# Delta mixers: the triangular inverse grown by fours, X turned from its transpose, beta taken in as the gram is read, and products in two banks in turn

## The diff under test

The inverse now grows by a factor of four in each of three levels, after a first step from 1 to 2. In a level, MS is formed as before, and the new blocks come from three products in a row (Horner's scheme, MS' being MS taken as the stationary operand): X1 = XT - MS' XT, then X2 = XT - MS' X1, and the new XT = XT - MS' X2. X is no longer carried along by a product of its own but turned from XT at the start of a level, and ScalarE copies it. Beta no longer scales k ahead of the gram and v ahead of the solve; it enters as a per-partition scalar where VectorE reads the gram out of PSUM, so the spread no longer carries it. The solve takes two PSUM units in turn instead of three, and the product beside it alternates between the other two. The first spread of a half, the head norms, the merges and the first turn of the gated output are placed elsewhere in the order, and blocks are stored head by head. Constants of rope and masks are laid out in another order so that a later buffer has its room. The number of beside pieces stays 48 in each mixer. The core of the diff:

```diff
-        same = (i[:, None] // (2 * b)) == (i[None, :] // (2 * b))
-        c[f"mg{n}"] = (same & ((i[:, None] // b) % 2 == 0) & ((i[None, :] // b) % 2 == 1)).astype(f)
+    for n, (b, wide) in enumerate(((1, 2), (2, 8), (8, 32), (32, 128))):
+        same = (i[:, None] // wide) == (i[None, :] // wide)
+        c[f"mg{n}"] = (same & (i[:, None] // b < i[None, :] // b)).astype(f)
 ...
+        def gate_spread_pe(pe, l, n, slot):
+            pe.wait_ge(ab_bc, l * GH + n + 1)
+            acc = take_unit(pe, f"sp{l}{n}", slot)
+            b = bc[n % 2]
+            pe.matmul(acc[:, 0:T], b[:, 0, :], triu_ones, start=True, stop=False)
+            pe.matmul(acc[:, P:T], b[:, 1, :], triu, start=False, stop=True).then_inc(tick(psum_full), 1)
+
+        def gram_pe(pe, l, n, slot):
+            acc = take_unit(pe, f"gr{l}{n}", slot)
+            k, q = cv[:, 8 + n, :], cv[:, n, :]
+            pe.matmul(acc[:, 0:T], k[:, 0:P], k, start=True, stop=True)
+            pe.matmul(acc[:, T:384], k[:, P:T], k[:, P:T], start=True, stop=True)
+            pe.matmul(acc[:, 512:768], k[:, 0:P], q, start=True, stop=True)
+            pe.matmul(acc[:, 768:896], k[:, P:T], q[:, P:T], start=True, stop=True).then_inc(tick(psum_full), 1)
+
 ...
             if half == 0:
+                gate_spread_pe(pe, l, 0, a)
+                beside_next(pe, l)
                 pe.wait_ge(qk_norm, 4 * l + 4)
-            h0 = half * HALF
-            spread(h0)
             for n in range(h0, h0 + HALF):
+                if n > h0 or half == 1:
+                    beside_next(pe, l)
                 if n + 1 < h0 + HALF:
-                    spread(n + 1)
-                gram(n)
-                for _ in range(1 if n < h0 + CHAIN_BESIDE else 2):
-                    beside_next(pe, l)
-            for _ in range(4):
-                beside_next(pe, l)
 ...
-            for lev in range(1, 7):
-                pe.wait_ge(c_out, 7 * s + lev + 1)
-                pe.wait_ge(x_out, 13 * s + 2 * lev)
-                acc = take_unit(pe, f"m{lev}{l}{half}")
-                for i in range(8):
-                    mm = pe.matmul(acc[:, i * P:(i + 1) * P], CT[:, i, :], X[:, i, :], start=True, stop=True)
+                    gate_spread_pe(pe, l, n + 1, a)
+                gram_pe(pe, l, n, b)
+            beside_next(pe, l)
 ...
+            def turn_x(lev):
+                acc = take_unit(pe, f"t{lev}{l}{half}", next(slots))
+                for g in range(2):
+                    if lev == 0:
+                        pe.wait_ge(xt_out, 11 * s + 1 + g)
+                    elif g == 0:
+                        pe.wait_ge(xt_out, 11 * s + 2 + 3 * lev)
+                    for i in range(4 * g, 4 * g + 4):
+                        mm = pe.transpose(acc[:, i * P:(i + 1) * P], XT[:, i, :], ident)
 ...
                 mm.then_inc(tick(psum_full), 1)
                 beside_next(pe, l)
-                pe.wait_ge(m_out, 6 * s + lev)
-                if lev < 6:
-                    acc = take_unit(pe, f"p{lev}{l}{half}")
-                    for i in range(8):
-                        mm = pe.matmul(acc[:, i * P:(i + 1) * P], XT[:, i, :], MS[:, i, :], start=True, stop=True)
-                    mm.then_inc(tick(psum_full), 1)
-                acc = take_unit(pe, f"q{lev}{l}{half}")
+
+            def times(unit, left, right):
+                acc = take_unit(pe, unit, next(slots))
                 for i in range(8):
-                    mm = pe.matmul(acc[:, i * P:(i + 1) * P], MS[:, i, :], XT[:, i, :], start=True, stop=True)
+                    mm = pe.matmul(acc[:, i * P:(i + 1) * P], left[:, i, :], right[:, i, :], start=True, stop=True)
                 mm.then_inc(tick(psum_full), 1)
                 beside_next(pe, l)
 ...
+            turn_x(0)
+            for lev in range(1, LEVELS + 1):
+                pe.wait_ge(c_out, 8 * s + 2 * lev + 2)
+                pe.wait_ge(x_out, LEVELS * s + lev)
+                times(f"m{lev}{l}{half}", CT, X)
+                pe.wait_ge(m_out, LEVELS * s + lev)
+                times(f"q1{lev}{l}{half}", MS, XT)
+                for j in (2, 3):
+                    pe.wait_ge(xt_out, 11 * s + 2 + 3 * (lev - 1) + j - 1)
+                    times(f"q{j}{lev}{l}{half}", MS, X)
+                if lev < LEVELS:
+                    turn_x(lev)
 ...
+            heads_times(f"u2{l}{half}", lambda i: XT[:, 2 * i + 1, :], vb[:, 1, c])
+            if half == 0:
+                beside_next(pe, l)
+            else:
+                pe.wait_ge(gdn_lo, l + 1)
+                turn_half_pe(pe, f"ogdn{l}", o_gdn, 0, BESIDE_SLOT[4])
             pe.wait_ge(u_out, 2 * s + 2)
-            acc = take_unit(pe, f"o{l}{half}")
+            if half == 0:
+                gate_spread_pe(pe, l, HALF, b)
+            acc = take_unit(pe, f"o{l}{half}", next(slots))
 ...
+            def masked(n):
+                unit = f"gr{l}{n}"
+                acc = full(dve, unit)
 ...
+                    for t, c in enumerate((slice(0, T), slice(T, 384))):
+                        i_ = dve.scalar_tensor_tensor(dst[:, n - h0, c], acc[:, 512 * k + c.start:512 * k + c.stop],
+                                                      gbeta[:, n, 2 + t:3 + t], mask[:, c], ALU.mult, ALU.mult)
+                    i_.then_inc(tick(a_out), 1)
+                free(unit)
+
 ...
                     decay(n + 1)
-                if n == HALF:
+                masked(n)
+            for g in range(2):
+                c = slice(4 * g, 4 * g + 4)
+                dve.wait_ge(c_out, 8 * s + 1 + g)
+                dve.tensor_tensor(XT[:, c, :], ident.unsqueeze(1).broadcast_to([P, 4, P]), CT[:, c, :],
+                                  ALU.subtract).then_inc(tick(xt_out), 1)
 ...
-            dve.wait_ge(c_out, 7 * s + 1)
-            idb = ident.unsqueeze(1).broadcast_to([P, 8, P])
 ...
-                    unit = f"p{lev}{l}{half}"
+                    merge_dve(dve, l, "ret", 1)
+                if (half, lev) == (0, 3):
+                    merge_dve(dve, l, "ret", 0)
+                for j in (1, 2, 3):
+                    unit = f"q{j}{lev}{l}{half}"
                     acc = full(dve, unit)
-                    i_ = dve.tensor_tensor(xf, xf, acc[:, :], ALU.subtract)
-                    i_.then_inc(tick(x_out), 1)
+                    dve.tensor_tensor(xtf if j == 3 else xf, xtf, acc[:, :], ALU.subtract).then_inc(tick(xt_out), 1)
                     free(unit)
-                unit = f"q{lev}{l}{half}"
-                acc = full(dve, unit)
-                i_ = dve.tensor_tensor(xtf, xtf, acc[:, :], ALU.subtract)
-                i_.then_inc(tick(x_out), 1)
-                free(unit)
 ...
+                pool.tensor_copy(bc[n % 2], gbeta[:, n, 0:2].unsqueeze(2).broadcast_to([P, 2, P])).then_inc(tick(ab_bc), 1)
 ...
+                for lev in range(LEVELS + 1):
+                    m = col(f"mg{lev}").unsqueeze(1).unsqueeze(1).broadcast_to([P, 2, 2, P])
+                    for g in range(2):
 ...
+                        a = AT[:, 2 * g:2 * g + 2, :].rearrange("p n (b c) -> p n b c", c=P)[:, :, 0:3:2, :]
+                        c = CT[:, 4 * g:4 * g + 4, :].rearrange("p (n b) c -> p n b c", b=2)
+                        pool.tensor_tensor(c, a, m, ALU.mult).then_inc(tick(c_out), 1)
 ...
-                pool.wait_ge(a_out, 2 * (l * GH + h0 + HALF))
-                for lev in range(7):
-                    if lev == 1:
-                        pool.wait_ge(x_out, 13 * s + 1)
-                    if lev >= 2:
-                        pool.wait_ge(m_out, 6 * s + lev - 1)
-                    m = col(f"mg{lev}").unsqueeze(1).broadcast_to([P, HALF, P])
-                    pool.tensor_tensor(CT[:, 0:HALF, :], AT[:, :, 0:P], m, ALU.mult)
-                    pool.tensor_tensor(CT[:, HALF:8, :], AT[:, :, T:384], m, ALU.mult).then_inc(tick(c_out), 1)
 ...
+            def copied(unit, dst, done):
+                act.activation(dst, full(act, unit)[:, 0:dst.shape[1]], ACT.Copy).then_inc(tick(done), 1)
+                free(unit)
 ...
+            for lev in range(1, LEVELS + 1):
+                copied(f"t{lev - 1}{l}{half}", X.rearrange("p n c -> p (n c)"), x_out)
+                copied(f"m{lev}{l}{half}", MS.rearrange("p n c -> p (n c)"), m_out)
```

More of the change, by code:

```diff
@@ L64, in shape_constants @@
         c[f"ret{h}"] = (np.concatenate([dg, off, dg], 1) * P ** -0.5).astype(f)
-    for n in range(7):
-        b = 1 << n
-        same = (i[:, None] // (2 * b)) == (i[None, :] // (2 * b))
-        c[f"mg{n}"] = (same & ((i[:, None] // b) % 2 == 0) & ((i[None, :] // b) % 2 == 1)).astype(f)
+    for n, (b, wide) in enumerate(((1, 2), (2, 8), (8, 32), (32, 128))):
+        same = (i[:, None] // wide) == (i[None, :] // wide)
+        c[f"mg{n}"] = (same & (i[:, None] // b < i[None, :] // b)).astype(f)
+    half = 64
+    fr = (np.float32(10000.0) ** (-np.arange(half, dtype=f) / np.float32(half))).astype(f)
```

(127 more changed lines are left out.)

73 lines of the change are left out of this document (23 added, 50 removed).

## The program it belongs to

```python
def gated_delta_rule(q, k, v, g, beta):
    # S_t = a_t (I - b_t k_t k_t^T) S_(t-1) + b_t k_t v_t^T, o_t = S_t^T q_t
    ...
    kb = kc * bc
    a_mat = jnp.einsum("bhnid,bhnjd->bhnij", kb, kc) * jnp.where(strict, decay_incl, 0.0)
    lhs = jnp.eye(CHUNK, dtype=jnp.float32) + a_mat
    u = lax.linalg.triangular_solve(lhs, vc * bc, left_side=True, lower=True, unit_diagonal=True)
    w = lax.linalg.triangular_solve(lhs, kb * jnp.exp(gc)[..., None], ...)
    qk = jnp.einsum("bhnid,bhnjd->bhnij", qc, kc) * decay_incl
    ...
def mixer_block(...):
    ...
    o = gated_delta_rule(q, k, v, g, beta)
    o = o * lax.rsqrt(jnp.mean(o * o, axis=-1, keepdims=True) + EPS) * gdn_gn.astype(f32)
    y_gdn = (o.reshape(B, T, GDN_V).astype(h.dtype) * jax.nn.silu(gz)) @ w_br_gdn
    merged = jax.nn.sigmoid(mg_ret) * y_ret + jax.nn.sigmoid(mg_gdn) * y_gdn
    return h + merged @ w_out
```

## Where the time went without the edit

| | |
|---|---|
| time, median of 3 (lowest, highest) | 2591.7 us (2591.3, 2592.32) |
| profiled execution (timed by its span, from its first to its last instruction) | 2588.6 us |
| TensorE (PE) busy | 2500.9 us, 97% |
| VectorE (DVE) busy | 1352.0 us, 52% |
| ScalarE (ACT) busy | 568.5 us, 22% |
| GpSimd (POOL) busy | 168.2 us, 6% |
| chain that ended last, by engine | PE 81%, DVE 6%, issue 6%, DMA 3%, ACT 3% |
| first mixer's solve, by the timeline | about 223 to 404 us |

### Its profile

How to read it: one execution, slowest core, us unless ns; L and a number is a source line. 1 busy time by engine, 2 the same in 40 slices (tenths; PEclk the granted TensorE clock), 3 DMA queues, 4 the chain that set the end, 5 groups by cost and what they waited for, 6 DMA issues and landing times.

```text
span 2588.6 us, 40927 instructions
## 1 busy us (share of the span) xinstructions
PE 2500.9 (97%) x17894; PEld 1998.8 (77%) x17894; DVE 1352.0 (52%) x1891; ACT 568.5 (22%) x931; POOL 168.2 (6%) x151
## 2 busy tenths in 40 slices
PE   8999999999999999999999899999999999989998
PEld 5787888999968788985333335958999978958998
DVE  4674323599467733222122112675599676774455
ACT  1263110110112721102222222231210212222111
POOL 0002220000000022100000000000000011020000
PEclk9999999999999999999999999999999999999999
DMA  7433123688444422116999997342598343433441
GB/s 263 163 131 109 55 66 130 235 335 316 151 146 147 147 82 70 66 65 213 358 370 348 354 363 255 114 148 96 213 339 318 117 163 131 149 112 122 169 158 74
DMA packets 230514, 476.42 MB, mean 184 GB/s; under 512 B 14273, under 2 KB 44609, under 8 KB 230209
## 3 DMA queue, kind: packets, MB, share of 16 engines
q1 hardware_dynamic: 229760, 472.28, 51.8%
q10 hardware_dynamic: 576, 1.52, 0.2%
HBM read 472.70 MB, written 1.05 MB: 183 GB/s over the span
## 4 chain that ended last, share of the span: by engine, by line
PE 81%; DVE 6%; issue 6%; DMA 3%; ACT 3%; SPq 2%; POOL 1%; DVEq 0%; ACTq 0%; POOLq 0%
PE ps L518 17%; PE ps L1827 16%; PE ps L2370 10%; PE ps L591 9%; PE ps L583 8%; PE ps L2005 7%; PE ps L1245 2%; PE ps L1256 2%; SPq L3572 2%; PE ps L1252 1%; DMA ring<-in_exp_w_up 1%; PE ps L2336 1%; PE ps L2669 1%; DVE work L1500 1%; PE ps L2417 0%
## 5 line engine op out<-in xcount | busy, mean ns | idle before, releaser
L518 PE MATMUL ps<-xu,ring 128*128 128x256 f32 x1792 | 410.5, 384 | 22.8 <-issue 9.3
L518 PEld LDWEIGHTS ps<-xu,ring 128*128 128x128 f32 x1792 | 338.8, 193 | 69.0 <-issue 21.9
L591 PEld LDWEIGHTS ps<-xu,ring 128*128 128x128 f32 x2336 | 266.6, 193 | 7.6 <-issue 6.2
L591 PE MATMUL ps<-xu,ring 128*128 128x128 f32 x2336 | 268.9, 276 | 2.6 <-ACT xu L969 2.3
L1827 PE MATMUL ps<-xu,work 128*128 128x128 f32 x2112 | 238.8, 275 | 0.0
L1827 PEld LDWEIGHTS ps<-xu,work 128*128 128x128 f32 x2112 | 237.3, 192 | 0.0
L583 PE MATMUL ps<-ring,xu 128*128 128x512 f32 x520 | 231.0, 601 | 1.3 <-DVE ring L676 1.3
L583 PEld LDWEIGHTS ps<-ring,xu 128*128 128x128 f32 x520 | 99.0, 192 | 122.1 <-issue 117.9
L2370 PE MATMUL ps<-ring,work 128*32 128x512 f32 (+1 forms) x1776 | 183.6, 562 | 8.7 <-ACT ring L2441 6.1
L1827 PE MATMUL ps<-xu,ring 128*128 128x128 f32 x1584 | 181.4, 276 | 2.6 <-ACT xu L969 1.9
L1827 PEld LDWEIGHTS ps<-xu,ring 128*128 128x128 f32 x1584 | 179.0, 192 | 4.5 <-issue 3.8
(11 more groups left out here) (481 smaller groups left out, 3384.0 us busy)
## 6 DMA issues: line engine op xcount, KB each, us to landing
ring<-in_w_in SPq DMA_DIRECT2D x71, 1024.0 KB, 5.1
work<-in_ada_w SPq DMA_DIRECT2D x48, 1024.0 KB, 10.8
ring<-in_attn_w_in SPq DMA_DIRECT2D x36, 1024.0 KB, 5.2
ring<-in_ffn_w_in SPq DMA_DIRECT2D x32, 1024.0 KB, 7.6
ring<-in_exp_w_down SPq DMA_DIRECT2D x112, 256.0 KB, 4.9
ring<-in_exp_w_gate SPq DMA_DIRECT2D x88, 256.0 KB, 4.7
ring<-in_ffn_w_out SPq DMA_DIRECT2D x22, 1024.0 KB, 8.4
ring<-in_exp_w_up SPq DMA_DIRECT2D x80, 256.0 KB, 4.8
```

Of the source, the lines that this page charges most:

```text
L518: mm = pe.matmul(acc[:, m * T:(m + 1) * T], w[:, k, m * P:(m + 1) * P], src[:, half * 4 + k, :], start=(half == 0 and k == 0 and m % 2 == ...
L591: mm = pe.matmul(acc[:, m * P:(m + 1) * P], w[:, k, m * P:(m + 1) * P], x[:, k, :], start=(start and m == 0 and k == 0), stop=True, skip_g ...
```

## Timing with the edit

The edit saved 2.5% of the run time.

| | before | after |
|---|---|---|
| time, median of 4 (lowest, highest) | 2592.01 us (2591.3, 2592.37) | 2527.28 us (2524.75, 2532.66) |
| ratio, 95% interval | | 0.9752 (0.9738 to 0.9766) |
| span of the profiled execution | 2588.6 us | 2526.6 us (that execution was timed at 2528.46 us) |
| first solve, second solve | 198.67, 200.35 us | 170.28, 169.01 us |
| both solves; all the rest of the span | 399.0; 2189.6 us | 339.3; 2187.3 us |

The change took 64.7 us off the median and 62.0 us off the profiled span. A "solve" is read from the timeline, in every run alike: from the start of the mixer's first spread to the start of the second turn of its gated output (212.52 to 411.19 us before, 213.16 to 383.44 us after, in the first mixer; the 223 to 404 us given for it above were too narrow). The two solves hold 59.7 of the 62.0 us.

The account below looks back on a forecast made before the run. TensorE was taken to set the pace in the two delta mixers, so removed products come off the end: 28.6 + 7.1 + 14 - 3 = 47 us less, giving 2545 us, range 2531 to 2561.

Parts of the forecast that it names:

- Products of the inverse: Inverse, four halves: 12 sets of products instead of 17, three sets of turns instead of one, saving 28.6 us.
- Beta out of the spread: Spreads of both delta mixers: two 128-column products fewer per head, 32 at 0.22 us each, saving 7.1 us.
- Subtractions not wholly covered: Inverse levels: three waits for VectorE, each just covered by a gate product piece; 3 us allowed where 36 subtractions are not.
- Waits around the inverse: TensorE's idle stretches and lower clock: earlier spreads and gram not awaiting beta close about half, 7 us per mixer, 14 both.
- Two units in turn as a danger: Two banks stop TensorE running ahead; 36 subtractions and 24 copies each show about 0.9 us: about 2600 us, slower 0.02.

## Looking back

### Why the forecast fell short

The forecast was 47 us less, at 2545 us, in a range of 2531 to 2561; the kernel took 2527.3 us, 64.7 us less and below the range. The direction and the largest term held; the term for the waits around the inverse was too small by 10 us.

**The main cause.** The kernel is faster first of all because TensorE, which has no idle time through the inverse, has fewer products to do: in each of four halves five sets of 1.78 us less and two sets of turns of 0.87 us more, 28.6 us in all. With the old inverse put back into the new kernel the two solves (the whole stretch of each mixer from its first spread to the second turn of its gated output) took 31.3 us more, and with 16 sets of products added (28.5 us by their length) they took 28.6 us more. The second cause is nearly as large: the solves are 59.7 us shorter, the products taken away make 35.7 of that, and the other 24.0 us are time in which TensorE no longer waits, or no longer runs at half clock, around the inverse. Its idle time in the two solves fell from 23.1 to 7.0 us, and three stretches at the lower clock went, 1.7 us each; 2.8 us of the 24.0 are not placed.

**Products of the inverse, 28.6 us: held.** The set lasted 1.78 us and the turn 0.87 us in the kernel after as before.

**Beta out of the spread, 7.1 us: held for the most part.** With beta put back into the spread, alone, the two solves took 5.9 us more (345.1 against 339.3), as two kinds of pauses shrank by 1.2 us. In a kernel where most other work stood at its old places, the same edit made 7.2 us (362.0 against 354.8).

**Subtractions not wholly covered, 3 us against: did not occur.** A level waits for VectorE three times, and the forecast took 1.22 us of subtraction under 1.73 us of gate product to be "just covered", and then charged 3 us for it without a wait that showed it. The trace after shows every product at its full spacing and no idle time.

**Waits around the inverse, "close about half: 7 us for each mixer, 14 for both": this step failed.** They closed by 24.0 us. It was called the loosest term, and four things were wrong with it. Its 7 us are not half of what it listed: the three stretches of idle time add up to 7.7 us, and the lower clock in one of them (0.93 over 26 us) to 1.8 us, so half would have been 4.7 us, and all of it for both mixers 19 us, still less than went. It was drawn from three windows of the first mixer and left out the 2.96 us at the end of the solve, where a sigmoid stood ahead of the copy that TensorE needed. It saw one drop of the clock, while the second mixer of the kernel before had a second one behind that last pause (0.83 over 10 us, 1.7 us lost). And the share was a guess, where the order of instructions told which waits would go: the head norm's power leaves GpSimd's order ahead of the spread's copy, and the gate product no longer waits for its unit at the first turn.

What closed them is shown in part. With the norm, the spreads, the turns and the gate products put back to their old places, and nothing else, the two solves took 15.5 us more; with the norm alone put back they took 3.2 us more. The other 8.4 us were already gone in a kernel that had the new inverse but those old places and beta in the spread: its solves took 362.0 us, 37.0 less than before, against 28.6 us of products. Its trace has 5.3 us less of pauses ahead of the first turn, 1.8 us less at the ends, where ScalarE now copies ahead of the sigmoid, and one stretch at the lower clock less; which edit closed the pause ahead of the turn stays open. With the new places kept, the old inverse brought back only 2.7 us beyond its products; with the old places it was not run.

**Two units in turn as a danger: not so.** It was the strongest way to slower, at 2600 us, with 0.9 us for each subtraction and copy. No set of products waits for its unit in the inverse of the trace after.

**Outside the solves** nothing was forecast. The profiled spans differ there by 2.3 us and the medians by about 5; with the same work this part varied by 7 us between the profiles, so no cause is claimed. The solves alone would have brought the time to 2532.3 us, just inside the range; these 5 us took it below.

### What to carry to other kernels

Where one engine is busy without a break, price a change by its instructions and their spacing: here added sets of products cost what their length said to 0.1 us in 28. Around such a stretch, go through the waits one by one and ask of each what stands ahead of its releaser in the other engine's order, above all small steps such as a norm's power or a sigmoid that no one waits for yet; do not take a share of them. Go through the whole stage, to its last hand-over, and keep a piece of independent work for that one too.

### What had not been expected of the hardware

A short pause of TensorE can cost more than itself. After 2.28 us of idle time between the halves, in both mixers, and after 2.96 us at the end of the second solve, the granted clock of the kernel before fell from 2.4 to 1.2 GHz for a while (0.83 over 10 us in the windows), but after the same 2.96 us in the first mixer it did not:

```profile
401.00:411.00 10.00, 7.04 (x35) 6.03 (x34) 3.35 (x5) 4.27 (x8) 1.64 (x1) 1.00 0.11 43
...
404.21 7.14 PE L518 MATMUL ps<-xu,ring 128*128 128x256 f32 x32 [2.96 <-issue]
...
1104.09 8.83 PE L518 MATMUL ps<-xu,ring 128*128 128x256 f32 x32 [2.96 <-issue]
```

The same 32 instructions took 1.7 us longer in the second mixer. With the norm, spreads, turns and gate products at their old places the clock fell after 2.04 us in both mixers, and again in both when beta was put back as well (0.86 over 12 us); with the change it did not fall after 1.18 us. Every drop seen in a solve came behind a pause of over 2 us, and each lost about 1.7 us. The Trainium skill, "TensorE: Matmul & The Clock Gate", section "What's actually happening", says that the clock has two levels only and depends on how busy the engine has been recently. The trace agrees in that every drop followed idle time. That the same pause was once followed by a drop and once not shows that the length of the pause alone does not tell whether it comes.
